# Fourier mixer on channel frequencies 0 to 64, with sums in pairs, a fold in 64-column parts and twelve token tiles projected in attention

### Which function is being tuned?

```python
def fourier_mix(u, w_fourier):
    B, T, _ = u.shape
    ug = u.reshape(B, T, FOURIER_GROUPS, FOURIER_GROUP_DIM).astype(jnp.float32)   # 4 groups of 128 channels
    f = jnp.fft.fft2(ug, axes=(1, 3), norm="ortho").real.astype(u.dtype)
    return jnp.einsum('btgc,gcd->btgd', f, w_fourier).reshape(B, T, FOURIER_WIDTH)

# in the layer, with h_lat = modulate(rms_norm(x, g_pre_mix), sh_m, sc_m)
        u_f, q_a, kv_a, kr_raw = jnp.split(p_lat, [FOURIER_WIDTH, KV_COL, KV_COL + KV_LORA_RANK], axis=-1)
...
        attn_l = mla_attention(qn_l, qr_l, k_nope, k_rope, v_all)      # 8 heads, 2048 queries, 2304 keys
        four_l = fourier_mix(u_f, w_fourier[l])
        y_lat = jnp.concatenate([four_l, attn_l], axis=-1) @ w_out[l]  # 512 + 512 channels -> 1024
        x = x + gt_m * rms_norm(y_lat, g_post_mix[l])
        h2 = modulate(rms_norm(x, g_pre_ffn[l]), sh_f, sc_f)
        x = x + gt_f * rms_norm(swiglu(h2, w_gate[l], w_up[l], w_down[l]), g_post_ffn[l])
```

### Which lines change?

- Inputs of the mixer are real, so its channel frequencies 65 to 127 mirror 63 to 1. The channel stage now computes cosines of frequencies 0 to 64 and sines of 0 to 63; the position stage puts two groups of 64 frequencies into one matmul (unit 0: groups 0 and 1, unit 1: groups 2 and 3), and unit 2 holds frequency 64 of all four groups in 4 rows. The position jobs go from 16 to 10.
- VectorE forms the sum and the difference for both directions of the channel frequency (four results of a pair of jobs instead of two). These are taken out of the eviction at the job's end and placed in two steps in groups away from a unit's end.
- Frequency 64 is kept in a tile of its own (`s64`) and put into `catT` by four DMAs.
- The fold of the linear map uses four matmuls of 64 by 256 columns per job instead of one of 128 by 512, since rows of `w_out` now stand in another order.
- Twelve token tiles are projected within attention instead of eleven.

```diff
@@ -31,9 +31,9 @@
     return next(m for m, (n, k) in enumerate(GROUPS) if n <= tile < n + k)
 
 
-NYA = 11
-
-ND = 11
+NYA = 12
+
+ND = 12
 
 RATE = 0.28
 
@@ -55,11 +55,11 @@
 
 
     last = {k: max(n for n, x in enumerate(SETS) if x[0] == k) for k in range(12)}
-    at = {0: [("y", 12), ("Y", 12), ("X", 11)], 1: [("S", 11), ("M", 1), ("y", 13), ("Y", 13), ("X", 12)],
+    at = {0: [("y", 12), ("Y", 12)], 1: [("M", 1), ("y", 13), ("Y", 13), ("X", 12)],
           2: [("S", 12), ("m", 1), ("y", 14), ("Y", 14), ("X", 13)], 3: [("S", 13), ("y", 15), ("Y", 15), ("X", 14)],
           5: [("S", 14), ("X", 15)], 6: [("S", 15)],
           12: [("M", 2), ("m", 2)], 13: [("W", 0)], 17: [("W", 1)], 20: [("M", 3), ("m", 3)], 25: [("W", 2)], 29: [("W", 3)]}
-    q = [("y", 11), ("a", 15), ("Y", 11)]
+    q = [("a", 15)]
     for n in range(88):
         if n == 44:
             q += [("Z", t) for t in range(8)]
@@ -84,8 +84,8 @@
 
     jobs = [(("ada", 2), 8)] + [(("gate", 4, nh), 16) for nh in range(2)]
     jobs += [(("ch", ci), 31) for ci in range(17)] + [(("gate", 5, nh), 44) for nh in range(2)]
-    pos = [(("pos", n, part), 0) for n in range(8) for part in range(2)]
-    jobs += pos[:8] + [(("ada", 3), 85)] + pos[8:] + [(("mid",), 0)] + [(("wfo", i), 102) for i in range(8)]
+    pos = [(("pos", n, part), 0) for n in range(6) for part in range(2) if n % 3 < 2 or part == 0]
+    jobs += pos[:5] + [(("ada", 3), 85)] + pos[5:] + [(("mid",), 0)] + [(("wfo", i), 102) for i in range(8)]
     return jobs + [(("y", t, nh), 73 + 72 * (t // 4)) for t in range(NYA) for nh in range(2)]
 
 
@@ -97,7 +97,7 @@
     if kind in ("gate", "y"):
         return [0.216] * 8
     if kind == "pos":
-        return [0.216] * (5 if job[2] == 0 and job[1] < 4 else 4)
+        return [0.216] * (5 if job[2] == 0 and job[1] < 3 else 4)
     return [0.6] if kind == "mid" else [0.23]
 
 
@@ -155,6 +155,26 @@
 
 Y_STEPS = y_steps()
 M0 = 304
+
+
+def sum_steps():
+
+
+    ends = {group_of(18 * u + 17) for u in range(32)}
+    end_of = {j: m for m in SIDE_END for j in SIDE_END[m]}
+    plan = {}
+    for j, job in enumerate(SIDE):
+        if job[0] == "pos" and (job[2] == 1 or job[1] % 3 == 2):
+            m = end_of[j] + (end_of[j] + 1 in ends)
+            m = min(m, end_of[j + 1])
+            plan.setdefault(m, []).append((job[1], 0))
+            m += 1 if m + 2 not in ends else 2
+            m = min(m, end_of[j + 1])
+            plan.setdefault(m, []).append((job[1], 1))
+    return plan
+
+
+SUM_STEPS = sum_steps()
 
 
 def block_of(i):
...
@@ -297,7 +318,10 @@
     ropet = [T("ropet%d" % i, [128, 2, 512], F32, R8 + i * 4 * KB) for i in range(2)]
     tmpb = [T("tmpb%d" % i, [128, 512], F32, R3 + (30, 28, 26, 22)[i] * KB) for i in range(4)]
     QTl = [T("QT%d" % g, [128, 8, 512], BF16, R2 + g * 8 * KB) for g in range(4)]
-    PQ = T("PQ", [128, 16, 512], BF16, R5)
+    PQ = T("PQ", [128, 16, 256], BF16, R5)
+    P64 = T("P64", [128, 8, 4], BF16, R5 + 8 * KB)
+    csz = T("csz_s", [128, 192], BF16, R5 + 8 * KB + 64)
+    s64 = T("s64", [4, 2048], BF16, R5 + 9 * KB)
     catT = T("catT", [128, 8, S], BF16, R3)
     UT = T("UT", [128, 4, S], BF16, R4)
     tabs = T("tabs", [128, 16, 512], BF16, R4)
@@ -416,7 +440,7 @@
         return wd0[:, fc, :] if fc < 16 else wd1[:, fc - 16, :]
 
     def ybank(t):
-        return {11: 2, 12: 0, 13: 4, 14: 2, 15: 0}[t]
+        return {12: 0, 13: 4, 14: 2, 15: 0}[t]
 
     def x1s(t):
 
...
@@ -696,35 +720,49 @@
                 e.wait_ge(v_end, 5)
                 e.wait_ge(l_csc, 16)
             for g in range(4):
-                if ci < 16:
-                    m = e.matmul(psum[:, b, g * 128:(g + 1) * 128], lhsT=UT[:, g, ci * 128:(ci + 1) * 128],
-                                 rhs=csc[:, 0:128] if ci < 8 else csc[:, 128:256], start=True, stop=True)
+                if ci < 8:
+                    m = e.matmul(psum[:, b, g * 65:(g + 1) * 65], lhsT=UT[:, g, ci * 128:(ci + 1) * 128], rhs=csc[:, 0:65], start=True, stop=True)
+                elif ci < 16:
+                    m = e.matmul(psum[:, b, g * 64:(g + 1) * 64], lhsT=UT[:, g, ci * 128:(ci + 1) * 128], rhs=csc[:, 128:192], start=True, stop=True)
                 else:
-                    m = e.matmul(psum[0:1, b, g * 128:(g + 1) * 128], lhsT=u512[:, g:g + 1], rhs=csc[:, 0:128], start=True, stop=True)
+                    m = e.matmul(psum[0:1, b, g * 65:(g + 1) * 65], lhsT=u512[:, g:g + 1], rhs=csc[:, 0:65], start=True, stop=True)
             return m
 
+        def unit_of(un, ci):
+
+            return P64[:, ci, :] if un == 2 else PQ[:, ci, un * 128:(un + 1) * 128]
+
+        def row_of(un):
+            return prow[:, 256:260] if un == 2 else prow[:, un * 128:(un + 1) * 128]
+
         def position(n, part, c, b):
 
 
-            par, g = n // 4, n % 4
+            par, un = n // 3, n % 3
+            out = pb(b, 512, 0, 4) if un == 2 else pb(b)
             if n == 0 and part == 0 and c == 0:
                 e.wait_ge(v_side, JOB["ch", 16] + 1)
                 e.wait_ge(l_tab, 16)
-                e.wait_ge(l_alt, 16)
+                e.wait_ge(l_alt, 32)
             if c == 4:
-                if g == 0:
+                if n == 0:
                     e.wait_ge(v_bfo, 2)
                 for k in range(2):
-                    e.matmul(psum[:, b, 0:1], lhsT=csc[:, 0:128], rhs=bfo[:, k, g:g + 1], start=False, stop=False)
-                return e.matmul(pb(b), lhsT=prow[:, g * 128:(g + 1) * 128], rhs=altt[:], start=False, stop=True)
+                    if un == 2:
+                        e.matmul(psum[0:4, b, 0:1], lhsT=bfo[:, k, :], rhs=csc[:, 64:65], start=False, stop=False)
+                    else:
+                        for j in range(2):
+                            e.matmul(psum[:, b, 0:1], lhsT=csz[:, 64 - 64 * j:192 - 64 * j], rhs=bfo[:, k, 2 * un + j:2 * un + j + 1], start=False, stop=False)
+                return e.matmul(out, lhsT=row_of(un), rhs=altt[:], start=False, stop=True)
             ci = (part * 2 + par) * 4 + c
-            return e.matmul(pb(b), lhsT=PQ[:, ci, g * 128:(g + 1) * 128], rhs=tabs[:, ci, :], start=c == 0, stop=c == 3 and (part == 1 or par == 1))
+            return e.matmul(out, lhsT=unit_of(un, ci), rhs=tabs[:, ci, :], start=c == 0, stop=c == 3 and (part == 1 or par == 1))
 
         def centre(b):
-            for g in range(4):
+            for un in range(3):
+                out = psum[0:4 if un == 2 else 128, b, un:un + 1]
                 for c in range(4):
-                    e.matmul(psum[:, b, g:g + 1], lhsT=PQ[:, c, g * 128:(g + 1) * 128], rhs=altt[:, 0:1], start=c == 0, stop=False)
-                m = e.matmul(psum[:, b, g:g + 1], lhsT=prow[:, g * 128:(g + 1) * 128], rhs=altt[:, 0:1], start=False, stop=True)
+                    e.matmul(out, lhsT=unit_of(un, c), rhs=altt[:, 0:1], start=c == 0, stop=False)
+                m = e.matmul(out, lhsT=row_of(un), rhs=altt[:, 0:1], start=False, stop=True)
             return m
 
         def fold_wf(i, b):
@@ -732,7 +770,12 @@
             if i == 0:
                 e.wait_ge(l_wf, 16)
                 e.wait_ge(l_wout, 16)
-            return e.matmul(pb(b), lhsT=wf[:, i // 2, :], rhs=wout[:, i // 2, (i % 2) * 512:(i % 2 + 1) * 512], start=True, stop=True)
+            for half in range(2):
+                for j in range(2):
+                    g = i // 4 * 2 + j
+                    m = e.matmul(psum[j * 64:j * 64 + 64, b, half * 256:(half + 1) * 256], lhsT=wf[:, g, half * 64:half * 64 + 64],
+                                 rhs=wout[:, g, (i % 4) * 256:(i % 4 + 1) * 256], start=True, stop=True)
+            return m
 
         def gate_sum(n, nh, p, b):
             if nh == 0 and p == 0:
@@ -747,6 +790,7 @@
         def project_out(t, nh, ch, b):
             if t == 0 and nh == 0 and ch == 0:
                 e.wait_ge(v_side, JOB["wfo", 7] + 1)
+                e.wait_ge(l_s64, 64)
             if t % 4 == 0 and nh == 0 and ch == 0:
                 e.wait_ge(v_side, JOB["heads", t + 3] + 1)
             return e.matmul(pb(b), lhsT=catT[:, ch, t * 128:(t + 1) * 128], rhs=wout[:, ch, nh * 512:(nh + 1) * 512], start=ch == 0, stop=ch == 7)
@@ -809,10 +853,9 @@
 
         for kind, n in SEQ:
             if kind == "y":
-                if n == 11:
+                if n == 12:
                     e.wait_ge(a_exp, NG)
                     e.wait_ge(v_side, len(SIDE))
-                if n == 12:
                     e.wait_ge(v_cat, 1)
                 if n >= 14:
                     e.wait_ge(v_yt, n - 2)
@@ -1131,26 +1174,53 @@
             e.memset(UT[:, :, 1024:1025], 0.0).then_inc(v_end, 1)
 
         def keep_pq(ci, b):
-            if ci < 16:
-                e.tensor_copy(out=PQ[:, ci, :], in_=pb(b)).then_inc(v_side, 1)
+            groups = psum[:, b, 0:260].rearrange("p (g c) -> p g c", c=65)
+            if ci < 8:
+                e.tensor_copy(out=P64[:, ci, :], in_=groups[:, :, 64])
```

(87 more changed lines are left out.)

### What does the profiler show before the change?

How to read it: one execution, slowest core, us unless ns; L and a number is a source line. 1 busy time by engine, 2 the same in 40 slices (tenths; PEclk the granted TensorE clock), 3 DMA queues, 4 the chain that set the end, 5 groups by cost and what they waited for, 6 DMA issues and landing times.

```text
span 933.3 us, 17866 instructions; the slowest of 8 cores (924.5 to 933.3 us)
## 1 busy us (share of the span) xinstructions
PE 861.8 (92%) x6367; PEld 434.6 (47%) x6367; DVE 329.8 (35%) x558; ACT 445.3 (48%) x669; POOL 187.0 (20%) x206
## 2 busy tenths in 40 slices
PE   0668879799999999999999999999999999999997
PEld 0333333465565555555444444444444444444443
DVE  0226566974334455546252332111112222121112
ACT  3047656899999999999632111111111111111111
POOL 3044321100000233322352110012321000000322
PEclk9979999999999999999999999999999999999999
DMA  8993833584642182152897989577231654410232
GB/s 176 194 251 86 168 83 55 115 142 112 99 71 92 37 169 92 66 118 91 136 249 139 146 132 159 80 105 166 91 135 46 91 78 58 65 27 1 91 136 90
DMA packets 71956, 103.53 MB, mean 111 GB/s; under 512 B 20272, under 2 KB 49456, under 8 KB 71744
## 3 DMA queue, kind: packets, MB, share of 16 engines
q0 software_dynamic: 37792, 46.47, 34.7%
q1 hardware_dynamic: 34080, 55.93, 20.2%
HBM read 125.58 MB, written 16.78 MB: 153 GB/s over the span
## 4 chain that ended last, share of the span: by engine, by line
PE 79%; DMA 7%; DVE 5%; issue 4%; POOL 2%; ACT 2%; SPq 1%; DVEq 0%; POOLq 0%; ACTq 0%
PE ps L853 16%; PE ps L838 15%; PE ps L833 15%; PE ps L662 11%; PE ps L686 7%; PE ps L553 5%; DMA win<-w_in 4%; PE ps L752 3%; DMA h2T<-p7xw 2%; PE ps L721 1%; PE ps L745 1%; DMA QT<-Rq 1%; PE ps L620 1%; ACT junk L875 1%; POOL Rq L1405 1%
## 5 line engine op out<-in xcount | busy, mean ns | idle before, releaser
L969 ACT ACTIVATE PT<-ps 128x1024 bf16<-128x1024 f32 x230 | 228.1, 1035 | 8.7 <-PE ps L662 4.8
L838 PE MATMUL ps<-h2T,wst 128*128 128x512 bf16 x704 | 166.3, 379 | 0.5 <-DVE act L1319 0.5
L833 PE MATMUL ps<-h2T,wst 128*128 128x512 bf16 x704 | 166.3, 379 | 0.0
L662 PE MATMUL ps<-QT,KT 96*128 96x512 bf16 x512 | 161.7, 379 | 2.3 <-ACT PT L969 1.5
L981 ACT ACTIVATE sg<-ps 128x512 f32<-128x512 f32 x88 | 52.5, 597 | 232.1 <-PE ps L833 232.0
L853 PE MATMUL ps<-wd,act 128*128 128x512 bf16 x704 | 152.3, 379 | 0.0
L1319 DVE TENSOR_TENSOR act<-sg,ps 128x512 bf16<-128x512 f32 x88 | 60.5, 688 | 219.5 <-PE ps L838 219.2
L686 PEld LDWEIGHTS ps<-Vt,PT 128*128 128x128 bf16 x1840 | 84.3, 97 | 61.2 <-issue 15.0
L838 PEld LDWEIGHTS ps<-h2T,wst 128*128 128x128 bf16 x704 | 68.8, 98 | 83.8 <-issue 1.0
L853 PEld LDWEIGHTS ps<-wd,act 128*128 128x128 bf16 x704 | 68.9, 98 | 83.1
L833 PEld LDWEIGHTS ps<-h2T,wst 128*128 128x128 bf16 x704 | 68.8, 98 | 82.9 <-issue 0.4
(11 more groups left out here) (177 smaller groups left out, 769.7 us busy)
## 6 DMA issues: line engine op xcount, KB each, us to landing
wst<-w_gate POOLq DMA_DIRECT2D x10, 1024.0 KB, 12.8
wst<-w_up POOLq DMA_DIRECT2D x10, 1024.0 KB, 17.7
xst<-x SPq DMA_DIRECT2D x16, 512.0 KB, 8.6
wring<-w_ada POOLq DMA_DIRECT2D x4, 2048.0 KB, 20.5
p7x<-x SPq DMA_DIRECT2D x16, 512.0 KB, 4.9
x1s<-p7x SPq DMA_DIRECT2D x16, 512.0 KB, 3.2
p7x<-x1s SPq DMA_DIRECT2D x16, 512.0 KB, 4.1
out<-p7x SPq DMA_DIRECT2D x15, 512.0 KB, 2.9
```

Of the source, the lines that this page charges most:

```text
L662: s = e.matmul(pb(n % 5), lhsT=k_of(h, n % 18), rhs=QTl[tq][0:96, h, :], start=True, stop=True)
L833: m = e.matmul(pb(6), lhsT=wst[k % 2][0][:, kc, fi * 128:(fi + 1) * 128], rhs=h2T[tok // 512][:, kc, :], start=kc == 0, stop=kc == 7)
L838: m = e.matmul(pb(7), lhsT=wst[k % 2][1][:, kc, fi * 128:(fi + 1) * 128], rhs=h2T[tok // 512][:, kc, :], start=kc == 0, stop=kc == 7)
L969: e.activation(out=pt_of(m)[:], in_=psum[:, n0 % 5:n0 % 5 + k, :].rearrange("p a b -> p (a b)"), func=AF.Exp).then_inc(a_exp, 1)
```

### How long did it take before?

| | us |
|---|---|
| time, median of 3 runs (lowest to highest) | 933.5 (933.2 to 935.77) |
| time of the profiled execution | 934.85 |
| span of its slowest core (all: 924.5 to 933.3) | 933.3 |
| TensorE matmuls busy | 861.8 (92%) |
| ScalarE busy | 445.3 (48%) |
| VectorE busy | 329.8 (35%) |
| GpSimd busy | 187.0 (20%) |

### What was expected?

Attention was taken as bound by nearly full TensorE and ScalarE, with dense TensorE work behind it. Terms -1.0 (attention), -2.6 (twelfth tile) and +0.2 (slack) gave -3.4 us, so 930.1 us, range 926.5 to 934.5.

### Did it help?

The kernel now needs 0.85% more time.

The change made the kernel slower: 941.8 us (median of 5 runs, 939.3 to 946.6) beside 933.5 us before, a ratio of 1.0085 (95% interval 1.0052 to 1.0119). Forecast was 930.1 us, at most 934.5.

What follows compares the result with a forecast made beforehand.

Steps and rivals of the forecast that it cites:

- TensorE's side work sets the pace a little, so half of what is saved comes back, -1.0 us: Attention, 290 to 440 us: TensorE's side work slightly limits exponentials; half of about 2.1 us net TensorE saving counts, -1.0 us.
- the 1.0 forecast for the whole stage: Attention stage: net about -2.1 us of TensorE work, counted half because ScalarE is nearly as full, -1.0 us.
- The term for the fold: Fold within attention: 1,024 columns issued per job instead of 512, at most +1.8 us of TensorE.
- the twelfth tile gives 3.6 us behind attention, less 1.0 for the division and 0.2 for the slack: Behind attention: tile 11's 3.6 us go, transposes wait about 1.0 us (leaving -2.6), and slack swallows about 0.2 us.
- the empty 1.03 us at the last division: End of attention: without tile 11 covering the last division, the transposes wait about 1.0 us.
- the slack of 2.3 us: Feed-forward set first needing tokens 512 and up: operand done 2.3 us before its start; swallows about 0.2 us of gain.
- The way named as the strongest to a slower kernel: Attention: VectorE's sum pairs and four-part folds delay divisions and side banks, 0.2 us per 32 head units; 937 us, slower 0.10.

### Why was the prediction wrong?

**The main cause of the slower kernel: TensorE ran out of instructions, a wait that the prediction did not have.** The changed kernel takes 941.8 us, 1.0085 of the 933.5 before. (Groups are the exponentials of attention in their order, 346 of them, of one or two key tiles each.) Moving only the start of the 2 MB load of `w_out` from group 96 to group 111 brought it to 1.0033 (937.4 us); moving only the adaLN column job, 64 matmuls of two columns, to a later place brought it to 1.0017 (936.5 us), which also took away other waits. Under the load the 16 KB block that holds TensorE's instructions from number 4282 on landed late: in seven of eight cores TensorE stood 1.7 to 3.3 us (start to start) and went on 1.2 to 1.6 us after the landing, and in six cores the granted clock fell for a while around that point. Both edits removed this stop in every core (with the column job later, three cores stand 1.0 to 1.3 us one block further on). Groups 103 to 129 of the exponentials took 25.3 us with the stop, 21.2 us with the load later and 20.6 us before the change: 4.1 of the 7.7 us that attention lost. The kernel before had passed the same boundary at the same instruction number with the block landed 1.3 to 2.6 us ahead in the six cores counted, and in core 4 it stopped for 0.94 us. The prediction had no such term: it priced work and dependences, and this was a margin of time. The change used it up by placing the short matmuls a little earlier, with fewer long ones around them (6.8 us for the block ahead of the boundary, where it took 7.4 to 7.9 before), and the next block landed 7.1 to 8.5 us behind the entry of that one instead of 4.8 to 6.5. Why it came later is open.

In timed runs the size is less sure than in the traces. With eleven token tiles in attention, moving the load brought 1.0047 to 1.0021, so 2.4 us; with twelve it brought 1.0085 to 1.0033, 4.9 us. And the changed kernel with the old fold, which kept the stop in six cores, took 1.0037 (938.6 us), no more than without the stop. That the stop costs time is shown; what share of the 0.85% it has is known only as about a third to six tenths.

**The step "TensorE's side work sets the pace a little, so half of what is saved comes back, -1.0 us" failed.** It read 1.22 exponentials per us in the full stretch against 1.4 in the last 10 us. The 1.4 is too high: it counts 14 exponentials that touch a window of 10 us. From start to start the last twelve took 9.14 us, 1.31 per us. The changed kernel has twelve groups, 91 to 103, in which little side work is left (three 512-column matmuls of the position stage instead of twelve), and they take 9.9 us; before they took 9.8. So they were within 0.7 us of ScalarE's own pace already. In core 3 of the changed kernel, 240 to 244 us lies in them (columns: length, TensorE matmuls, weight loads, VectorE, ScalarE, GpSimd, granted clock, DMA share, GB/s):

```profile
240.00:244.00 4.00, 3.61 (x47) 1.94 (x43) 1.09 (x4) 4.00 (x6) 1.43 (x2) 1.00 0.01 2
```

ScalarE is full (4.00 of 4) and TensorE is not (3.61). Slots emptied beside a full ScalarE gave nothing. The one place where less TensorE work was time is the channel stage, groups 36 to 54: 14.0 us instead of 15.1 in cores without a stop. These 1.1 us are near the 1.0 forecast for the whole stage, but they came there alone, and more than that was lost elsewhere.

**The term for the fold came near by luck, and its weight was wrong.** It was "at most +1.8 us" of TensorE for four 64-column matmuls per job instead of one 128-column matmul, and half of it was to count. TensorE needed 0.34 us per job instead of 0.22, 1.0 us for the eight jobs. But with one matmul per job, groups 129 to 144 took 13.7 us instead of 15.4: the stage paid 1.7 us, and nothing of it was swallowed.

**Missing was what closes up when jobs are removed.** This is read from the traces and was not tried alone. The projections now start directly behind the last fold copy (TensorE stands 1.6 to 1.9 us, start to start) and the ninth tile directly behind the copy of the heads (1.9 us); before, only the first of the two had a wait, of 0.9 us. Groups 264 to 310 take 39.4 us instead of 38.4. Groups 68 to 91, with nearly the same position matmuls and twice the sums, take 0.6 us more, and groups 112 to 129, also with pairs of sums, 0.9 us more with the load later than before the change; that it is the pairs of sums that do it was not tried alone. In cores without a block that came late, attention takes 284.2 us instead of 281.8, with no gain left of the smaller work.

**The step "the twelfth tile gives 3.6 us behind attention, less 1.0 for the division and 0.2 for the slack" failed.** The first feed-forward set does start 2.5 us after the start of the last exponential instead of 5.0, so the 2.6 us are there at first. By the end they are gone: the part behind attention takes 482.3 us (median of cores) instead of 480.9, and 480.2 to 481.1 in the three other kernels with twelve tiles; with eleven tiles and everything else as changed it takes 480.8 and 481.0. Two things took them. Behind the empty 1.03 us at the last division, which was sized rightly, the clock fell in four of eight cores, and there eight matmuls take 3.0 to 3.4 us instead of 1.89. And the slack of 2.3 us was read at the wrong consumer: it was taken at TensorE's first set with the second block of tokens, but VectorE waits for these tokens earlier in its program, with the product behind it that an earlier set needs. TensorE, now earlier, waits there in some cores, with the load later 1.42 and 1.92 us in one. This is the larger of the two: the four cores of the changed kernel with such a stop of over 2 us took 483.3 to 483.8 us behind attention, the four others 479.6 to 481.3, whether their clock fell or not.

**The way named as the strongest to a slower kernel** was VectorE's pairs of sums with the fold, which hold back divisions and the side banks, 937 us. The 937.4 us with the load moved agree with it in the number only: the fold's 1.7 us are shown, the sums are not, and the waits for the last division and for transposed tokens were no part of it. The late instructions were not in it at all. A slower kernel was given a chance of one in ten, and the range ended at 934.5 us.

Open are: how much of the remaining 0.2 to 0.3% is the pairs of sums, why the block of instructions landed later than before the change, and the sign of what the twelfth tile does in timed runs (1.0021 with eleven and 1.0033 with twelve tiles, with intervals that overlap).

### What carries over to other kernels?

Work taken off one of two engines that are both full can give nothing, as it did here in groups 91 to 103. Look first for a stretch where the other engine waits for it, or for one that already lacks this work, and take rates from start to start and not from a count in a short window. When jobs are taken out of a dealt schedule, list which jobs become neighbours, and for each whether the second needs the first's eviction, and what else the evicting engine has in its program. Where an engine stops with "issue" as the reason, look at the instruction packets and at the large transfers beside them: a load that can start later is a cheap thing to move away from a burst of short instructions.

### What did the runs show of the hardware?

- TensorE's instructions came in blocks of 256 (16 KB packets). Beside the 2 MB load, TensorE resumed 1.2 to 1.6 us after a block had landed, and whole stops were 1.7 to 3.3 us. Another boundary, 1536 instructions earlier, stops some of the cores in every kernel, the one before too: 1.1 to 3.5 us in three of its cores, and up to 5.3 us with the load later and eleven tiles.
- A block's packet started only after TensorE had entered the block before it. At one boundary it landed 1.7 to 4.9 us behind that entry without the 2 MB load beside it, and 4.8 to 8.5 us behind it with the load (six cores each, the kernels before and after and the one with the load later).
- Behind a stop of TensorE with 1.03 us idle the granted clock fell from 2.4 to 1.2 GHz in four of eight cores, and the four others kept full clock behind the same stop. Over the four profiled kernels with twelve tiles it fell in 16 of 32 cores, and at this place in none of 24 with eleven tiles, where the projection of a tile fills the stop.
- Four matmuls with 64-column weights and 256 moving columns, in pairs into the two halves of the partitions, took 0.34 us from the first to the next instruction, beside 0.22 us for one with 128-column weights and 512 columns; four times 256 columns one after the other would be 0.43 us by that rate (an estimate), so they overlapped in part.
